# Cached values used and released in quarters between the turns of the next batch's keys

## The diff under test

Value pages are placed so that each of slots 4 to 7 holds one quarter `j` of all four column groups. The values matmuls of a batch are split into four quarters, each with a wait for its own slot and a count on its semaphore when it is done; GpSimd asks for the four pages of quarter `j` of the next batch when quarter `j` of this one is done. Quarters 0 and 1 of batch `i - 1` stand in turn `i` behind key slots 2 and 3, quarters 2 and 3 in turn `i + 1` behind key slots 0 and 1. The copy of the product moves to the next turn with them. The new tokens' scores of head `g` are now in column group `g` (the mask, the exponentials, their maxima and sums are 128 partitions high in place of 32), and their values are four matmuls of 128 columns in place of one of 512.

```diff
-        def four_pages(eng, cache, b, g, s, done):
-            for j in range(4):
-                page = eng.value_load(pages[0:1, b * NPG + 4 * g + j:b * NPG + 4 * g + j + 1], min_val=0, max_val=159)
-                eng.dma_start(ring[:, s, j * 512:(j + 1) * 512],
-                              cache[ds(page, 1), :, :].rearrange("o p n -> p (o n)")).then_inc(done, 16)
+        def page_in(eng, cache, b, page, s, place, done):
+            page = eng.value_load(pages[0:1, b * NPG + page:b * NPG + page + 1], min_val=0, max_val=159)
+            eng.dma_start(ring[:, s, place * 512:(place + 1) * 512],
+                          cache[ds(page, 1), :, :].rearrange("o p n -> p (o n)")).then_inc(done, 16)
...
             for b in range(NB):
-                if b:
-                    pool.wait_ge(s_pvd, b)
-                for g in range(4):
-                    four_pages(pool, cv, b, g, 4 + g, s_vpool[g])
+                for j in range(4):
+                    if b:
+                        pool.wait_ge(s_pvd, 4 * (b - 1) + j + 1)
+                    for g in range(4):
+                        page_in(pool, cv, b, 4 * g + j, 4 + j, g, s_vpool[j])
...
-                        last = mm(psum[0:32, 3, b * NSMP:(b + 1) * NSMP], qp[:, h, b, :], kT[:, h, SEQ:T], h == 0, h == H - 1)
+                        last = mm(psum[32 * h:32 * h + 32, 3, b * NSMP:(b + 1) * NSMP], qp[:, h, b, :], kT[:, h, SEQ:T], True, True)
...
-                tr(psum[0:NSMP, 7, 0:32], E[0:32, 512:544], 32)
+                tr(psum[0:NSMP, 7, 0:P], E[:, 512:544])
...
-            def values(i):
-                pe.wait_ge(s_pT, i + 1)
-                if i:
-                    pe.wait_ge(s_pvs, i)
+            def values(i, j):
+                if j == 0:
+                    pe.wait_ge(s_pT, i + 1)
+                    if i:
+                        pe.wait_ge(s_pvs, i)
+                pe.wait_ge(s_vpool[j], 64 * (i + 1))
                 for g in range(4):
-                    pe.wait_ge(s_vpool[g], 64 * (i + 1))
-                mm(psum[0:32, 5, :], pT[0:NSMP, 512:544], vt[0:NSMP, 2, :], True, False)
-                for j in range(4):
+                    last = mm(psum[32 * g:32 * g + 32, 5, :], pT[:, j * P + 32 * g:j * P + 32 * g + 32],
+                              ring[:, 4 + j, g * 512:(g + 1) * 512], j == 0, j == 3)
+                if j == 2:
                     for g in range(4):
-                        last = mm(psum[32 * g:32 * g + 32, 5, :], pT[:, j * P + 32 * g:j * P + 32 * g + 32],
-                                  ring[:, 4 + g, j * 512:(j + 1) * 512], j == 0 and g > 0, j == 3)
+                        mm(psum[32 * g:32 * g + 32, 5, g * P:(g + 1) * P], pT[0:NSMP, 512 + 32 * g:544 + 32 * g],
+                           vt[0:NSMP, 2, g * P:(g + 1) * P], False, False)
                 last.then_inc(s_pvd, 1)
...
                 turn_keys(i, 0)
                 if i == 0:
                     new_scores()
+                if i > 1:
+                    values(i - 2, 2)
                 turn_keys(i, 1)
+                if i > 1:
+                    values(i - 2, 3)
                 if i:
                     exps_turn(i - 1)
                 turn_keys(i, 2)
+                if i:
+                    values(i - 1, 0)
                 turn_keys(i, 3)
                 if i:
-                    values(i - 1)
+                    values(i - 1, 1)
                 scores(i)
...
             pe.wait_ge(s_gelu, 1)
+            values(NB - 2, 2)
+            values(NB - 2, 3)
             for i in range(3):
                 glu(i)
             exps_turn(NB - 1)
...
             glu(3)
-            values(NB - 1)
+            for j in range(4):
+                values(NB - 1, j)
...
                 turned_keys(i, 1)
+                if i > 1:
+                    values_out(i - 2)
                 if i:
                     turned_exps(i - 1)
                 turned_keys(i, 2)
                 turned_keys(i, 3)
-                if i:
-                    values_out(i - 1)
                 max_of(i)
```

More of the change, by code:

```diff
@@ L111, in constants @@
             m[:, :, q, b, (key // NS == b) & (key % NS <= q)] = 0
-    put("newmask", m.reshape(H * QC, NB * NSMP))
+    on_tile = np.full((4, H, 2, NS, NB, NSMP), NEG)
+    for g in range(4):
+        on_tile[g, g] = m[g]
+    put("newmask", on_tile.reshape(4 * H * QC, NB * NSMP))
     put("ones", np.ones((P, 128)))
@@ L269, in build @@
         qp = at(6912, H, NB, H * QC)
-        E = ring[:, 9, 0:640]
-        pT = ring[:, 9, 640:1184]
+        E = ring[:, 9, 0:544]
+        pT = ring[:, 9, 544:1184]
         head_sq = ring[:, 9, 1184:1696]
         o_sq, o_rms = ring[:, 9, 1184:1312], ring[:, 9, 1312:1440]
-        snw = ring[0:32, 9, 1696:1952]
+        snw = ring[:, 9, 1696:1952]
         PV = ring[:, 10:12, :].rearrange("p s n -> p (s n)").rearrange("p (b n) -> p b n", b=NB)
@@ L277, in build @@
         smax, nbias, esum = (at(sm + 8 * i, NB) for i in range(3))
-        esum_new, smax_new = at(sm + 24, NB, n=32), at(sm + 32, NB, n=32)
+        esum_new, smax_new = at(sm + 24, NB), at(sm + 32, NB)
         tmax, tsum = at(sm + 40, 32, n=NB), at(sm + 72, 32, n=NB)
@@ L444, in keys @@
                     sp.wait_ge(s_ktv, 8 * (b - 1) + 2 * g + 2)
-                four_pages(sp, ck, b, g, g, loaded[g])
+                for j in range(4):
+                    page_in(sp, ck, b, 4 * g + j, g, j, loaded[g])
             for g in range(4):
@@ L457, in _ @@
                 load(name, src.rearrange("(k p) n -> p k n", p=P), slot(name).rearrange("p (k n) -> p k n", k=2))
-            sp.wait_ge(s_pvd, NB)
+            sp.wait_ge(s_pvd, 4 * NB)
             for i in range(4):
@@ L660, in exps @@
                     act.wait_ge(s_eT, i)
-                nc.scalar.activation(E[0:32, 512:544], snw[:, i * NSMP:(i + 1) * NSMP], ACT.Exp, scale=SCALE,
-                                     bias=nbias[0:32, i:i + 1], accum_out=esum_new[:, i:i + 1])
+                nc.scalar.activation(E[:, 512:544], snw[:, i * NSMP:(i + 1) * NSMP], ACT.Exp, scale=SCALE,
+                                     bias=nbias[:, i:i + 1], accum_out=esum_new[:, i:i + 1])
                 nc.scalar.activation(E[:, 0:512], psum[:, 3, :], ACT.Exp, scale=SCALE, bias=nbias[:, i:i + 1],
@@ L1515, in max_of @@
                 step(nc.vector.tensor_reduce(smax[:, i:i + 1], psum[:, 3, :], AX.X, ALU.max))
-                step(TT(smax[0:32, i:i + 1], smax[0:32, i:i + 1], smax_new[:, i:i + 1], ALU.max))
+                step(TT(smax[:, i:i + 1], smax[:, i:i + 1], smax_new[:, i:i + 1], ALU.max))
                 TS(nbias[:, i:i + 1], smax[:, i:i + 1], -SCALE, None, ALU.mult).then_inc(s_nbias, 1)
@@ L1521, in turned_exps @@
                 if i:
-                    v.wait_ge(s_pvd, i)
-                CP(pT[0:NSMP, 512:544], psum[0:NSMP, 7, 0:32])
+                    v.wait_ge(s_pvd, 4 * i)
+                CP(pT[0:NSMP, 512:640], psum[0:NSMP, 7, 0:P])
                 CP(pT[:, 0:512], psum[:, 4, :]).then_inc(s_pT, 1)
             def values_out(i):
-                v.wait_ge(s_pvd, i + 1)
+                v.wait_ge(s_pvd, 4 * i + 4)
                 CP(PV[:, i, :], psum[:, 5, :]).then_inc(s_pvs, 1)
@@ L1541, in _ @@
                     v.wait_ge(s_new, 1)
-                    step(TT(snw, psum[0:32, 3, 0:NB * NSMP], C("newmask", 32), ALU.add))
+                    step(TT(snw, psum[:, 3, 0:NB * NSMP], C("newmask"), ALU.add))
                     v.sem_inc(s_newread, 1)
@@ L1556, in _ @@
                     head_squares(i, 128)
+            values_out(NB - 2)
             v.wait_ge(s_ex, NB)
-            step(TT(esum[0:32, :], esum[0:32, :], esum_new, ALU.add))
+            step(TT(esum, esum, esum_new, ALU.add))
             v.sem_inc(s_stat, 1)
```

## The program it belongs to

```python
def diff_attend(q, q_pos, k_segs, v_segs, kpos_segs, lam):
    scale = HEAD_DIM ** -0.5
    scores = []
    for k, kp in zip(k_segs, kpos_segs):
        s = jnp.einsum('bqhcd,bkhcd->bhcqk', q, k, preferred_element_type=jnp.float32) * scale
        causal = kp[None, :] <= q_pos[:, None]
        scores.append(jnp.where(causal[None, None, None], s, NEG_INF))
    p = jax.nn.softmax(jnp.concatenate(scores, axis=-1), axis=-1)
    w = p[:, :, 0] - lam * p[:, :, 1]
    ...
    for v in v_segs:
        n = v.shape[1]
        outs.append(jnp.einsum('bhqk,bkhe->bqhe', w[..., off:off + n].astype(v.dtype), v,
                               preferred_element_type=jnp.float32))
...
# for the sample group
o = diff_attend(q, pos, [past_k, k], [past_v, v], [past_pos, pos], lam)
```

## Baseline

| | before |
|---|---|
| time, median of 3 runs (us) | 1766.57 (1763.52 to 1768.93) |
| profiled execution: time / span (us) | 1765.35 / 1762.5 |
| TensorE busy, share of the span | 1386.7 us, 79% |
| VectorE / ScalarE / GpSimd busy | 469.3 / 226.6 / 119.4 us |
| mean granted clock of TensorE | 0.91 of full speed |
| HBM read, mean rate | 519.76 MB, 304 GB/s |
| issues of value pages, by GpSimd | 128, 256 KB each, median 5.2 us to land |
| issues of key pages, by SyncE | 128, 256 KB each, median 5.2 us to land |

### Profiler output for the unedited kernel

The page is one execution under the profiler, slowest core; times in us unless marked ns, Lnnn a source line. Parts: engine busy times, 40 slices in busy tenths (PEclk is TensorE's granted clock), DMA queues, the critical chain, the costliest instruction groups (busy, mean ns, idle before and its releaser), DMA issues.

```text
span 1762.5 us, 19302 instructions
## 1 busy us (share of the span) xinstructions
PE 1386.7 (79%) x6269; PEld 579.3 (33%) x6269; DVE 469.3 (27%) x944; ACT 226.6 (13%) x450; POOL 119.4 (7%) x214
## 2 busy tenths in 40 slices
PE   3988755865644896999988889898988889898850
PEld 2536544532322654333222222222222222222210
DVE  1266786531321224511111111111110111111104
ACT  1104323321211001000000000000000000000001
POOL 0000001032231000000000000000000000000003
PEclk7998886886876796999999999999999999999985
DMA  9220016588675424799999999999999999999964
GB/s 387 80 96 1 1 64 198 173 305 287 226 284 186 167 96 149 278 418 417 420 416 420 417 419 418 418 419 416 419 416 420 418 418 419 417 420 416 419 272 140
DMA packets 124912, 536.24 MB, mean 304 GB/s; under 512 B 20865, under 2 KB 21602, under 8 KB 89026
## 3 DMA queue, kind: packets, MB, share of 16 engines
q1 hardware_dynamic: 97698, 476.22, 66.9%
q0 software_dynamic: 15920, 51.66, 8.3%
q10 hardware_dynamic: 11248, 7.81, 1.5%
HBM read 519.76 MB, written 15.88 MB: 304 GB/s over the span
## 4 chain that ended last, share of the span: by engine, by line
DMA 31%; PE 28%; SPq 18%; DVE 9%; issue 8%; POOLq 3%; POOL 1%; ACT 1%; ACTq 0%; DVEq 0%
PE psum L838 27%; DMA ring<-in_w_gate_up 16%; SPq L474 9%; DMA ring<-in_w_down 9%; SPq L469 8%; DMA ring<-in_cache_v 3%; POOLq L420 2%; DMA ring<-in_w_in 2%; PE psum L841 1%; POOL ring L421 1%; DMA arena<-in_b_down 1%; DVE ring L1412 1%; DVE arena L1752 1%; DVE ring L1413 1%; POOLq L421 0%
## 5 line engine op out<-in xcount | busy, mean ns | idle before, releaser
L838 PE MATMUL psum<-ring,arena 128*64 128x512 f32 (+3 forms) x3472 | 873.6, 600 | 119.9 <-DMA ring<-in_w_down 70.1
L838 PEld LDWEIGHTS psum<-ring,arena 128*64 128x64 f32 (+2 forms) x3472 | 257.7, 140 | 688.0 <-issue 410.5
L838 PE MATMUL psum<-arena,ring 128*128 128x288 f32 (+2 forms) x560 | 151.6, 428 | 108.0 <-DMA ring<-in_cache_v 92.5
L838 PE MATMUL psum<-arena 128*64 128x512 f32 (+6 forms) x896 | 177.1, 547 | 37.8 <-ACT ring L592 30.1
L838 PEld LDWEIGHTS psum<-arena,ring 128*128 128x128 f32 (+1 forms) x560 | 106.5, 204 | 141.5 <-issue 97.8
L1688 DVE TENSOR_SCALAR arena<-cst,arena 128x64 f32<-128x64 f32 x105 | 20.3, 251 | 434.5 <-PE psum L838 434.2
L1696 DVE COPY arena<-psum 128x512 f32<-128x512 f32 x34 | 23.5, 692 | 390.3 <-PE psum L838 387.9
L838 PEld LDWEIGHTS psum<-arena 128*64 128x64 f32 (+2 forms) x896 | 76.6, 156 | 126.9 <-issue 81.2
L794 POOL DMA_DIRECT2D expert_rows<-arena x66 | 34.4, 522 | 1123.9 <-ACT arena L737 1121.7
L841 PE MATMUL psum<-cst,arena 128*128 128x128 f32 (+2 forms) x410 | 67.8, 294 | 50.3 <-DVE arena L1267 15.4
L421 POOL DMA_DIRECT2D ring<-in_cache_v x128 | 70.0, 547 | 492.8 <-issue 492.8
(11 more groups left out here) (243 smaller groups left out, 613.1 us busy)
## 6 DMA issues: line engine op xcount, KB each, us to landing
ring<-in_w_gate_up SPq DMA_DIRECT2D x264, 1024.0 KB, 21.1
ring<-in_w_down SPq DMA_DIRECT2D x132, 1024.0 KB, 26.0
ring<-in_cache_k SPq DMA_DIRECT2D x128, 256.0 KB, 5.2
ring<-in_cache_v POOLq DMA_DIRECT2D x128, 256.0 KB, 5.2
expert_rows<-arena POOLq DMA_DIRECT2D x66, 128.0 KB, 5.6
ring<-in_w_in SPq DMA_DIRECT2D x8, 1024.0 KB, 23.6
ring<-in_w_gate SPq DMA_DIRECT2D x8, 1024.0 KB, 21.2
expert_rows<-arena POOLq DMA_DIRECT2D x1, 4608.0 KB, 36.0
```

The lines of the kernel that those rows point to most:

```text
L838: return nc.tensor.matmul(out, lhsT=a, rhs=b, start=start, stop=stop, skip_group_check=True)
```

## Forecast, written ahead of the run

It took the serial order of each batch as the limit before and DMA after: 52 us from six turns and 5 us after the last, 57 us in all, giving 1710 us, 1694 to 1728 in 8 cases of 10.

## On the chip

Run time went down by 4.0%.

| | before | after |
|---|---|---|
| time, median (us) | 1765.40 (1763.52 to 1768.93, 4 runs) | 1695.81 (1689.12 to 1698.14, 4 runs) |
| ratio, 95% interval | | 0.9597 [0.9565, 0.9629] |
| span of the profiled execution (us) | 1762.5 | 1693.3 |
| mean granted clock of TensorE | 0.91 | 0.926 |

Faster by 69.6 us; forecast were 56.6 us less than the 1766.57 us of before, 1710 us with a range of 1694 to 1728.

A forecast was written before the change was run, and what follows sets the result against it.

The forecast's parts named there:

- A quarter's pages are asked for as soon as its matmuls are done, while keys of the next batch are turned: In each cached-sample batch, 18.7 us of page issue and 6.1 us of landing would then lie beside TensorE's work.
- No resource is full; the order is the limit: In a 32 us batch period TensorE is busy 18.25 us, GpSimd's transfers 8.74, DMA engines 0.78; the serial order limits.
- Limited by DMA, 24 us a turn: Each batch moves 8.74 MB, 25 us at 350 GB/s; 24 us taken, 8.7 less than 32.7, so 52 us over six turns.
- After the last turn 5 us: Two quarters left to issue, not four: 9 us goes, late quarters (3 us) and branch-weight contention take some back; 5 us.
- The stages behind start earlier by the whole sum: Later stages' loads wait for this stage's slots, so they start earlier by the full 57 us.
- The three extra short matmuls for new keys: Extra TensorE work per batch, counted within some 19 us of TensorE time a turn.
- The way to slower: In-order TensorE stops at each quarter for late pages, holding keys and scores: turn 34 us, about 1778 us; slower 0.04.

## Looking back

### Why the prediction was right, and where its sizes were off

**The main cause.** Before, each batch's values formed a closed ring: 16 page issues on GpSimd at 1.15 us (18.4 us), some 6 us until the last page had landed, and some 7 us of values matmuls; the next batch's issues began only then, and a turn took 33 us with no engine full. Two things opened it, each worth about half of the gain. With each quarter waiting only for its own four pages, the matmuls in the order of before and the pages still asked for by whole batches, the kernel took 1726.6 us (27.5 us a turn; 1765.4 us before). It had the change's layout of the new tokens, which by itself gave nothing, as is shown below. With each quarter's places also given back as soon as its matmuls were done, it took 1697.6 us (23.3 us a turn). The change itself, which also spreads the quarters between the turns of the keys, took 1695.81 us (21.8 us a turn). Going back from it, release by whole batches alone cost 33.8 us (1729.64 us, 26.7 us a turn).

**"A quarter's pages are asked for as soon as its matmuls are done, while keys of the next batch are turned": right, but half of the cause.** The forecast put the whole gain down to this. It did not name the wait by quarters, which alone gave 38.8 us (1765.4 to 1726.6). And the place between the turns of the keys, which it made part of the overlap, is not needed: with the four quarters used one after another in the place of before, the time was 1697.6 us.

**"No resource is full; the order is the limit": right.** TensorE's work in the six turns hardly changed (114 us busy before, 106 us after, the latter at a higher clock). What went was 78.8 us of waiting for value pages in them; 22.3 us of waiting for key pages came in their place. One row was misread on the way: the 34 matmuls from 403.97 to 410.95 us, taken for values and scores, are the values alone, and the scores ran beside GpSimd's issues.

**"Limited by DMA, 24 us a turn": right in kind, mis-sized.** The turn took 21.8 us, and six turns gave 67.3 us where 52 were forecast. (They were counted from 32.7 us a turn; the six turns before took 33.0.) The step that failed is the division of a mean rate by a mean DMA share (273 GB/s at 0.78, so 350 at 1.0). The changed kernel moved 387 GB/s, in every turn between 382 and 395: 8.4 MB in 21.8 us. The trace before held this rate already. Its six turns, cut into 40 equal slices (DMA share in tenths, then GB/s):

```profile
DMA  9999944799971799990289996079999026999601
GB/s 379 379 389 385 384 175 118 241 313 382 388 258 33 199 324 379 389 365 12 105 253 336 394 384 230 3 221 289 393 390 382 26 71 214 362 410 400 239 3 31
```

Of the 22 slices with a 9, 18 moved 362 to 410 GB/s. The share is no scale of the rate: it read 1.04 at 387 GB/s here, and 1.06 at only 294 GB/s when half of the values were loaded to half of the partitions. That bytes are the limit is shown by loading half of the columns of the values: the turn fell to 18.7 us, GpSimd's issue time, and the waits for key pages from 22.3 to 8.4 us.

The Trainium skill's page "DMA: Bandwidth & Descriptors" (section "Where 436 GB/s comes from") puts the HBM side at about 358 GB/s for loads into SBUF, as one core's half of what a stack gives to two. This kernel runs on one core, and for it that was no ceiling: it moved 387 GB/s over the turns and 411 GB/s over the experts. No run here shows two cores loading at once.

**"After the last turn 5 us": near.** This is for the last batch, of which only two quarters were still to be issued; 6.3 us came from there. The turn ahead of the six, which no longer holds all four quarters of the first batch, gave 4.4 us that the sum did not have.

**"The stages behind start earlier by the whole sum": nearly, with a loss that was not foreseen.** 6.6 us were lost ahead of the experts and 2.2 us in them; the sum put both at nothing. From the product of the values with their weights (the eight batches' products, weighted and summed) to the first expert's rows the kernel took 131.5 us, not 124.9. The instructions are the same and their clock is not. The product itself, before and then after (us, busy by engine, TensorE's clock, DMA share, GB/s):

```profile
578.80:589.00 10.20, 10.09 (x64) 10.00 (x64) 0.00 (x0) 0.07 (x1) 0.00 (x0) 0.70 1.01 388
```

```profile
500.80:515.00 14.20, 13.83 (x65) 13.74 (x65) 0.00 (x0) 0.39 (x2) 0.00 (x0) 0.50 0.75 294
```

A clock of 0.50 is the lower of the two levels, 1.2 GHz, through the whole product; before, the product began at 1.00 and the clock fell to 0.50 some 4 us into it. It cost 3.7 us there and 2.8 us in the branch and output products (33.88 and 43.17 us busy, not 32.67 and 41.56). What lets the clock be higher or lower there was not isolated. The profiles narrow it for the product: it took 13.8 us in each of the six kernels with the new tokens in four column groups, and 10.1 and 11.5 us in the two with them in one (the kernel before, and the change with that part put back). In that last one the clock, too, was 1.00 at the start and fell some 2 us into the product. It is one profile of each, and how the layout could bring this about is not shown.

**The number.** That the time lies in the range, 1.8 us above its lower end, is in part luck: the turns and their two ends gave 21.0 us more than counted (15.3, 4.4 and 1.3), and the 8.8 us of loss took some of that back.

**The three extra short matmuls for new keys: no source of gain.** The forecast counted them into TensorE's 19 us a turn and gave them no part in the gain. With the new keys back in one column group the kernel took 1684.95 us, with turns of 22.4 us. If anything the new layout costs time; the intervals of the two ratios, 0.9535 to 0.9595 and 0.9565 to 0.9629, overlap, so that stays open.

**The way to slower did not occur.** It was that TensorE stops at each quarter for late pages, in a turn of 34 us. (Its 1778 us count from a turn of 32 us, the gain from one of 32.7.) TensorE did meet late pages in order, but these were key pages, 3.9 us at most, under a saturated DMA.

### What to carry to other kernels

Where a buffer is filled by many small transfers and given back as a whole, count the ring: all issues, one landing, the whole use. Waiting by parts and releasing by parts each cut that ring, here by about half of the gain each, and both were had without moving the use to other places in the order. Before sizing what remains, take the rate from the busiest stretches of the trace that move the same kind of rows (here 362 to 410 GB/s), not a mean rate divided by a mean busy share (350).

### What was not expected of the hardware

- Half the value bytes on partitions 0 to 63 freed nothing: 21.5 us a turn at 294 GB/s, against 21.8 us at 387 GB/s with all of them. The same number of bytes spread over all 128 partitions freed 3.1 us a turn, until GpSimd's issue was the limit. The Trainium skill's page "SBUF — State Buffer" (section on Door 1, the DMA port swizzle) says that DMA bandwidth depends on how many of 16 ports the partitions reach, and that the lower and the upper 64 partitions lie on different ports. These two runs agree with it: the lower half's ports had as much to take as before.
- A page issue on GpSimd takes 1.15 us from one to the next, whether the page moves 256 or 128 KB: 18.4 us for the sixteen of a batch. This is the floor that shows once the bytes are fewer.
